# An encoder trunk on eight cores: neighbourhood scores computed two heads at a time, one piece later, with three weight buffers in freed token space

## The chip, the cores and the metric

The kernel runs on all eight cores of one Trainium2 chip (two dies of four cores). Each core computes 128 of the 1024 tokens of the output and needs no other core: the keys, values and states that it needs from other tokens it computes itself. The metric is the device time of one launch in microseconds (us), that of the slowest core; times of several runs are given as their median.

## The reference

One layer of a hybrid encoder, x of 1 x 1024 x 1024 in f32. After an adaLN-modulated RMSNorm one wide projection feeds three token mixers; their outputs are projected, gated and merged; an FFN follows.

```python
h = rmsnorm(x, norm1_w) * (1.0 + scale1) + shift1
p = h @ w_in
o_na = neighborhood_attention(na_q, na_k, na_v, na_rpb)   # 8 heads of 64, 16x64 grid, window 8x16
o_gla = gla_branch(...)      # bidirectional gated linear attention, 4 heads, key 64, value 128
o_hg = hgrn2_branch(...)     # the same recurrence, 4 heads, key 128, value 128
merged = sig(g_na) * (o_na @ w_proj_na) + sig(g_gla) * (o_gla @ w_proj_gla) + sig(g_hg) * (o_hg @ w_proj_hgrn)
x = x + gate1 * (merged @ w_out)
h = rmsnorm(x, norm2_w) * (1.0 + scale2) + shift2
x = x + gate2 * ((silu(h @ w_ffn_gate) * (h @ w_ffn_up)) @ w_ffn_down)
return rmsnorm(x, final_norm_w)
# neighbourhood attention: softmax(q k^T / 8 + bias, masked to the window) v
```

## The kernel before

**Pieces.** All weights pass through the core once, as a stream of 1 MB pieces. Piece p has units, each of which is one product into a PSUM bank (three in turn). The pieces in their order: 0 and 1 values of HGRN, 2 to 5 its gates, 6 low-rank, 7 to 10 keys and values of GLA, 11 to 13 queries, 14 and 15 keys and 16 and 17 values of the neighbourhood attention (P_NK, P_NV), 18 and 19 its queries (P_NQ), 20 to 23 output gates (P_G), 24 to 35 merge gates (P_GATE), 36 to 41 projections (P_PR), 42 to 45 P_OUT, 46 to 67 P_UP and 68 to 78 P_DN of the FFN. A weight w is split in two, HI (ScalarE, high_part, L942) and LO = w - HI (VectorE, low_part, L544), and a product is three fp32r matmuls (L601): HI x hi, LO x hi, HI x lo of the activations. HS holds the normalised tokens, 16 rows of 1024 with eight positions of 128 tokens each; position 3 is the core's own block.

**Buffers.** SLOT, BEFORE and SPLIT_AT are worked out ahead by a planner: each piece takes the slot that comes free first. Four slots are a ring; further ones (JOINS) open as other data is done with: two "spread" ones in HS after piece 17 (LAST_HS), two "keys", two "na", and so on. SyncE issues every transfer in one queue in stream order (L474 on), so a wait of one holds back all behind it. SPLIT_AT and LOW_AT say at which piece ScalarE and VectorE may split a later one; high_ahead and low_ahead bound it in the stretches listed in CRITICAL.

**The stage that the change touches.** After the last unit of piece 17 outputs() (L754 on) makes the recurrences' own-block outputs: for each of 8 heads one full-height matmul (L760) and two with QD and SS (L761, L762), which for heads 4 to 7 have 64 rows. ScalarE squares them out of PM and takes the root, VectorE scales them into O (head_norms). At piece 20 TensorE turns the attention's queries (NQTOK to NQ, L718), and from there on each piece p carries step k = p - NA_AT, in this order on TensorE: scores of head k into PG (L775, one head, 64 rows), turn of head k-1's probabilities (NS, through PM, L718), and at odd k from 3 the product with the values (L785, "PV"), two heads side by side in halves of columns. VectorE adds the bias and takes the maximum (L1509), negates it (L1512), makes a LO split, and scales by the reciprocal sum (L1518, L1519); ScalarE does exponential and row sum (L1129) and copies the turned probabilities to NPT (L1111). Semaphores: max_ready, p_exp, p_scaled, pt_ready, pv_done; pg_free and pm_free free the PSUM tiles PG and PM. Gates are evacuated raw (GG for the output gates, GATES for the merge gates), and ten steps in, ScalarE runs their sigmoids at once (L1217, L1219), after which VectorE multiplies O by them (head_gates, L1498) and TensorE turns O at OT0_AT, piece 32. The order of HI splits and exponentials on ScalarE is that of the code: evacuation, exponential, copy, then the next split.

Of the kernel before, what the change touches and what calls it, by code (L numbers as in the profile page):

```python
# [13 lines left out]
P = 128  # L14
# [6 lines left out]
RAWS = RING + 10  # L21
SPREAD = (RING, RING + 1)
# [73 lines left out]
def ring_no(p, u):  # L96
# [19 lines left out]
JOINS = [("spread", LAST_HS, P_GATE[-1]), ("keys", P_NV[1], NP), ("na", P_G[0] + 9, P_PR[-1]), ("bias", P_GATE[-1], NP),  # L116
         ("gates", P_PR[-1], NP)]
ROOM_OF = {RING + 2 * n + j: name for n, (name, _, _) in enumerate(JOINS) for j in range(2)}
UNTIL = {RING + 2 * n + j: until for n, (_, _, until) in enumerate(JOINS) for j in range(2)}

SLOT, BEFORE, NTH_LOAD = {}, {}, {}
# [5 lines left out]
_free += [(JOINS[(k - RING) // 2][1] + 1, k) for k in range(RING, RAWS)]  # L127
for _e in STREAM:
    _free = [f for f in _free if _e[0] != "w" or _e[1] <= UNTIL.get(f[1], NP)]
    _free.sort(key=lambda f: f[0])  # L130
    _at, _k = _free.pop(0)
    if _e[0] == "w":
        _from = max(_from, int(_at) if _at < 2 else math.ceil(_at))
# [23 lines left out]
def low_split(p):  # L157
# [5 lines left out]
    if p in P_UP + P_DN:  # L163
# [4 lines left out]

NTH_DVE = [sum(SLOT[("w", q)] == SLOT[("w", n)] and low_split(q) > 0 for q in range(1, n + 1)) for n in range(NP)]
NTH_POOL = [sum(SLOT[("w", q)] == SLOT[("w", n)] and low_split(q) < COLS and q not in RAW_ONLY for q in range(n + 1)) for n in range(NP)]  # L170
LOW_AT = [P_OUT[0] if n in P_UP[1:3] else P_NQ[0] if n == P_G[0] else min(a + 1, n) for n, a in enumerate(SPLIT_AT)]
# [3 lines left out]
           + [f"s{h}" for h in range(8)] + ["dn"])  # L175
PM_USES = ([f"kd{c}" for c in range(6)] + ["qt", "oa", "nq", "gt"] + [f"pt{h}" for h in range(8)] + ["ot0", "mt0", "mt1"]
# [13 lines left out]
NA_AT = P_G[0]  # L190
NQ_AT = NA_AT
GT_AT = NA_AT
NA_STEPS = 10
OT0_AT = NA_AT + NA_STEPS + 2
GATES_RAW = NA_AT + NA_STEPS - P_GATE[0]
# [8 lines left out]
def high_ahead(p):  # L204

    if p in P_OUT:
        return NP if p == P_OUT[0] else 0
    if p in P_PR:
        return NP
    return 2 if p in P_NQ else 3 if p >= NA_AT + NA_STEPS - 2 else 1  # L210


def low_ahead(p):

    if p in P_OUT:
        return P_UP[2] - P_OUT[0] if p == P_OUT[0] else 0
    return 3 if p in P_PR[:-1] else 0 if p == P_PR[-1] else 2 if p == P_NQ[0] or p >= NA_AT + NA_STEPS - 2 else 0
# [8 lines left out]
def build(nc, cvec, prm, cst, xt, xo, stream, lup, bias, nfin, nwb, out):  # L226
    ctx = ExitStack()
    with ctx:
# [9 lines left out]
        pg_done, pg_free = sem("pg_done"), sem("pg_free")  # L238
        pm_done, pm_free = sem("pm_done"), sem("pm_free")
# [79 lines left out]
        raw_place = [raw_at + k * COLS * 4 for k in range(RING)] + [chunk(0), chunk(7) + NAT * 4]  # L319
# [49 lines left out]
        NS = [at(f"NS{k}", wk + k * 3072, [P, NAT]) for k in range(2)]  # L369
        NPT = [at(f"NPT{k}", wk + (6144, 9216, 16384)[k], [P, NAT]) for k in range(3)]  # L370
        O = at("O", wk + 12288, [P, 8, P])
# [52 lines left out]
        PAIRS = [at(f"PAIR{j}", chunk(15) if j == 7 else chunk(j) + 1024, [P, 2, 256]) for j in range(8)]  # L424
        GATES, GG = PAIRS[0:6], PAIRS[6:8]
        BIAS = [at(f"BIAS{h}", chunk(8 + h) if h < 7 else ss_at, [P, NAT]) for h in range(8)]
# [13 lines left out]
        PM = ctx.enter_context(nc.psum_tensor("PM", [P, T], F32))  # L440
        gates_dr = nc.dram_tensor("gate_rows", [2, KD, P], F32).ap()
# [18 lines left out]
        def _(sp):  # L460
# [3 lines left out]
            for s, e in enumerate(STREAM):  # L464
# [8 lines left out]
                elif SLOT[e] in ROOM_OF:  # L473

                    name = ROOM_OF[SLOT[e]]
                    if name == "spread":
                        sp.wait_ge(unit_done, UNITS_TO[LAST_HS])
# [17 lines left out]
                if e == ("w", P_G[1]):  # L495

                    sp.wait_ge(unit_done, UNITS_TO[LAST_HS])
# [5 lines left out]
                if e[0] == "w" and P_G[1] <= e[1] < P_G[1] + 4:  # L503
                    j = e[1] - P_G[1]
                    if j == 3:
                        sp.wait_ge(pm_done, PM_AT["oa"] + 1)
                    for h in (2 * j, 2 * j + 1):
                        sp.dma_start(BIAS[h][:, :], bias[h]).then_inc(x_bias_ld[j], 16)
# [75 lines left out]
        def _(pe):  # L584
# [167 lines left out]
            def outputs():  # L752
                take_pm("oa")
                pe.wait_ge(sel_done, 2 * NL)  # L754
                pe.wait_ge(qd_ready, 2)
                pe.wait_ge(ss_ready, 6)
                pe.wait_ge(v_ready, 32)
                for h, (tile, rows) in enumerate(HEADS):
                    to = PM[:, head_cols(h)]
                    pe.matmul(to, A[:, PLACE[h], :], VO[:, h // 4, (h % 4) * P:(h % 4 + 1) * P], start=True, stop=False)  # L760
                    pe.matmul(to, QD[0][rows, tile, :], SS[rows, tile, 0, :], start=False, stop=False)  # L761
                    last = pe.matmul(to, QD[1][rows, tile, :], SS[rows, tile, 1, :], start=False, stop=True)  # L762
                last.then_inc(pm_done, 1)

            def attend(k):

                if k < 8:
# [5 lines left out]
                    rows = ROWS[k % 2]  # L773
                    for lo, hi in ((0, HALF), (HALF, NAT)):
                        last = pe.matmul(PG[:, lo:hi], NQ[rows, k // 2, :], NK[rows, k // 2, lo:hi], start=True, stop=True)  # L775
                    last.then_inc(pg_done, 1)
                if 1 <= k <= 8:
                    pe.wait_ge(p_scaled, k)
                    turn(f"pt{k - 1}", [NS[(k - 1) % 2][:, n * P:(n + 1) * P] for n in range(5)])
                if k >= 3 and k % 2:  # L780
                    pair = (k - 3) // 2
                    pe.wait_ge(pt_ready, 2 * pair + 2)
                    for n in range(5):
                        for h in (2 * pair, 2 * pair + 1):
                            last = pe.matmul(PV[ROWS[h % 2], pair * P:(pair + 1) * P], NV[:, n, h * 64:(h + 1) * 64],  # L785
                                             NPT[h % 3][:, n * P:(n + 1) * P], start=(n == 0), stop=(n == 4))
                    last.then_inc(pv_done, 1)
# [75 lines left out]
            for p in range(NP):  # L863
# [22 lines left out]
                if p == NQ_AT:  # L886
                    pe.wait_ge(nqtok_ready, 2)
                    turn("nq", [NQTOK[:, n * P:(n + 1) * P] for n in range(4)])
                if NA_AT <= p < NA_AT + NA_STEPS:
                    attend(p - NA_AT)  # L890
                if p == GT_AT:

                    take_pm("gt")
                    pe.wait_ge(ada_used, NADA - len(ADA_PE))
                    pe.transpose(PM[0:KD, 0:P], MOD[:, 16:24], IDENT)
                    pe.transpose(PM[0:KD, P:2 * P], MOD[:, 40:48], IDENT).then_inc(pm_done, 1)
# [30 lines left out]
        def _(act):  # L927
# [196 lines left out]
            def attend(k):  # L1124
                if k == 0:
                    high_part(P_G[2])
                if k < 8:
                    act.wait_ge(max_ready, k + 1)
                    own(act, F(NS[k % 2][:, :], NS[k % 2][:, :], ACT.Exp, bias=SM[:, 18 + k % 2:19 + k % 2],  # L1129
                               accum_out=SM[:, 24 + k:25 + k]), p_exp)  # L1130
                if 1 <= k <= 8:
                    if k >= 4:
                        act.wait_ge(pv_done, (k - 4) // 2 + 1)
                    turned(f"pt{k - 1}", NPT[(k - 1) % 3][:, :], pt_ready)
                    act.sem_inc(pm_free, 1)

# [693 lines left out]
```

## Time and profile before

| | us |
|---|---|
| median of 2 runs | 578.36 (577.31 to 579.42) |
| the profiled execution | 577.83 |
| its span, slowest core (core 1) | 576.0 |
| spans of the eight cores | 571.4 to 576.0 |
| busy: TensorE, VectorE, ScalarE | 552.1, 406.9, 317.7 |
| mean granted TensorE clock, core 1 | 0.960 of full speed |

The span runs from the first to the last instruction of the core; the profiled execution took 1.8 us more. A busy time is the sum over an engine's instructions. Granted clock 1.0 is 2.4 GHz.

### The profile page before, as it was taken

How to read it: one execution, taken by the hardware profiler on the slowest of the kernel's cores; microseconds unless marked ns; L12 is line 12 of the kernel's file. 1: busy time of each engine (PE TensorE's matmuls, PEld its weight loads, DVE VectorE, ACT ScalarE, POOL GpSimd, SP SyncE). 2: the span in 40 equal slices, each digit the busy share in tenths (PEclk: the TensorE clock that was granted, in tenths of full speed). 3: DMA queues.
4: the chain of work that ended last, by engine and by line, in shares of the span. 5: the costliest groups of instructions: out<-in, count | busy, mean ns of one | idle time of the engine just before them, and what ended most of it. 6: DMA issues, size and time to landing. Idle time of an engine off the chain costs nothing.

```text
span 576.0 us, 9273 instructions; the slowest of 8 cores (571.4 to 576.0 us)
## 1 busy us (share of the span) xinstructions
PE 552.1 (96%) x3700; PEld 485.6 (84%) x3700; DVE 406.9 (71%) x633; ACT 317.7 (55%) x412; POOL 15.2 (3%) x18
## 2 busy tenths in 40 slices
PE   4999999999999999999999999999999899999994
PEld 1377998888868897999999998888988799999883
DVE  3386855998775664795878557777795578888863
ACT  4633553332225843847644268868972577777741
POOL 0000000000000000001322000000000000000000
PEclk9999999999999999999999999999999888888887
DMA  8986777621231505425210269999899999999600
GB/s 234 338 263 240 250 253 229 209 84 34 76 146 41 217 9 211 147 84 220 75 42 34 74 215 318 325 309 329 303 303 333 345 308 338 330 328 328 229 0 36
DMA packets 21938, 117.88 MB, mean 205 GB/s; under 512 B 2168, under 2 KB 6664, under 8 KB 9096
## 3 DMA queue, kind: packets, MB, share of 16 engines
q1 hardware_dynamic: 21896, 117.30, 61.3%
q8 instruction: 29, 0.48, 0.3%
q14 instruction: 13, 0.11, 0.1%
HBM read 116.76 MB, written 0.53 MB: 204 GB/s over the span
## 4 chain that ended last, share of the span: by engine, by line
PE 81%; DVE 6%; ACT 5%; DMA 5%; issue 2%; SPq 0%; ACTq 0%; DVEq 0%
PE BANK L601 58%; PE PG L704 6%; DMA XT<-in_xt 3%; PE PG L731 2%; PE PM L718 2%; DMA RAW<-in_stream 2%; ACT HI L942 2%; PE PG L748 2%; PE PG L775 2%; PE BANK L660 1%; DVE XT L1323 1%; PE BANK L678 1%; DVE LO L544 1%; PE PG L797 1%; PE PM L918 1%
## 5 line engine op out<-in xcount | busy, mean ns | idle before, releaser
L544 DVE TENSOR_TENSOR LO<-RAW,HI 128x2048 fp32r<-128x2048 f32 x72 | 162.1, 2258 | 21.9 <-ACT HI L942 20.7
L601 PE MATMUL BANK<-HI,HS 128*128 128x256 f32 x880 | 162.1, 286 | 1.6 <-DVE LO L544 1.2
L942 ACT ACTIVATE HI<-RAW 128x2048 fp32r<-128x2048 f32 x72 | 136.1, 1893 | 28.1 <-DMA RAW<-in_stream 16.3
L601 PEld LDWEIGHTS BANK<-HI,HS 128*128 128x128 f32 x880 | 137.0, 192 | 4.8 <-issue 2.4
L601 PE MATMUL BANK<-LO,HS 128*128 128x256 f32 x440 | 124.4, 283 | 0.0
L601 PE MATMUL BANK<-HS,HI 128*128 128x512 f32 (+1 forms) x384 | 110.8, 366 | 0.0
L601 PEld LDWEIGHTS BANK<-LO,HS 128*128 128x128 f32 x440 | 84.3, 192 | 0.0
L601 PEld LDWEIGHTS BANK<-HS,HI 128*128 128x128 f32 x384 | 69.7, 188 | 10.3 <-issue 0.2
L601 PE MATMUL BANK<-HS,LO 128*128 128x512 f32 (+1 forms) x192 | 69.6, 362 | 0.0
L1292 DVE CUSTOM_DVE_ANT_0 RAW<-RAW,CB 128x1024 f32<-128x1024 f32 x36 | 44.1, 1224 | 27.3 <-DMA RAW<-in_stream 26.2
L601 PE MATMUL BANK<-HI,H2H 128*128 128x256 f32 x168 | 52.7, 314 | 0.0
L601 PE MATMUL BANK<-HI,H2L 128*128 128x256 f32 x168 | 50.7, 302 | 0.0
L601 PE MATMUL BANK<-LO,H2H 128*128 128x256 f32 x168 | 50.7, 302 | 0.0
L601 PEld LDWEIGHTS BANK<-HS,LO 128*128 128x128 f32 x192 | 36.1, 188 | 4.7
L601 PEld LDWEIGHTS BANK<-HI,H2L 128*128 128x128 f32 x168 | 36.6, 218 | 0.0
L601 PEld LDWEIGHTS BANK<-HI,H2H 128*128 128x128 f32 x168 | 36.5, 218 | 0.0
L601 PEld LDWEIGHTS BANK<-LO,H2H 128*128 128x128 f32 x168 | 36.5, 218 | 0.0
L564 POOL TENSOR_TENSOR XB<-PXO 128x384 f32<-128x384 f32 x14 | 15.0, 1091 | 299.3 <-DVE QD L1463 263.4
L1033 ACT ACTIVATE FB<-BANK 128x512 f32<-128x512 f32 x8 | 4.8, 598 | 30.5 <-PE BANK L601 15.3
L1365 DVE TENSOR_TENSOR_SCAN PX<-FB,CK 128x128 f32<-128x128 f32 x42 | 17.9, 425 | 5.2 <-ACT FB L1103 3.8
L704 PE MATMUL PG<-HI,UH 128*128 128x512 f32 x44 | 19.3, 439 | 0.0
L1014 ACT ACTIVATE V<-BANK 128x256 f32<-128x256 f32 x16 | 6.2, 385 | 23.6 <-PE BANK L601 18.8
(273 smaller groups left out, 798.5 us busy)
## 6 DMA issues: line engine op xcount, KB each, us to landing
RAW<-in_stream SPq DMA_DIRECT2D x100, 1024.0 KB, 9.6
XT<-in_xt SPq DMA_DIRECT2D x4, 1024.0 KB, 13.0
BIAS<-in_bias SPq DMA_DIRECT2D x8, 320.0 KB, 9.8
RAW<-in_stream SPq DMA_DIRECT2D x2, 512.0 KB, 5.7
G<-gate_rows SPq DMA_DIRECT2D x2, 512.0 KB, 12.2
CSTG<-in_cst SPq DMA_DIRECT2D x1, 640.0 KB, 6.0
CB<-in_c SPq DMA_DIRECT2D x1, 512.0 KB, 5.6
XO<-in_xo SPq DMA_DIRECT2D x1, 512.0 KB, 12.1
```

What stands on the lines that cost most here:

```text
L544: ins = engine.tensor_tensor(part(LO, k, *c), part(RAW, k, *c), high_cols(p, *c).bitcast(F32), ALU.subtract)
L564: tell(engine.tensor_tensor(level_half(l, d, half), v[:, :, :, c], r[:, :, :, c], ALU.subtract), diff_ready[d])
L601: last = pe.matmul(to, l, r, start=(k == 0 and m == 0), stop=(k == n - 1 and m == 2))
L704: last = pe.matmul(PG[:, h * HALF:(h + 1) * HALF], l[:, t, :], wt(k, h * HALF, HALF)[r], start=(t == 0 and m == 0), stop=(t == KF - 1 and ...
L718: last = pe.transpose(PM[:, n * P:(n + 1) * P], src, IDENT)
L731: last = pe.matmul(PG[rows, d * P:(d + 1) * P], KDT[:, n, rows], (VA if d == 0 else V)[:, n, cols], start=(m == 0), stop=(m == len(ns) - 1))
L748: return pe.matmul(PG[:, head_cols(h)], XB[2 * l % 4][rows, tile, :], XB[2 * l % 4 + 1][rows, tile, :], start=True, stop=True)
L775: last = pe.matmul(PG[:, lo:hi], NQ[rows, k // 2, :], NK[rows, k // 2, lo:hi], start=True, stop=True)
L942: F(high_cols(p, 0, width), part(RAW, k, 0, width), ACT.Copy).then_inc(hi_done, 1)
L1014: ins = F(V[:, OTHER.index(pos), cols], to[:, 0:256], ACT.Copy)
L1292: step(dve.tensor_tensor_reduce(w, w, CB[:, :], 1.0, 0.0, ALU.mult, ALU.add, MOD[:, to:to + 1]))
L1365: step(dve.tensor_tensor_scan(PX[:, n, 1:], FB[:, pos * P:(pos + 1) * P], ONES, 1.0, ALU.mult, ALU.mult))
```

## The change

Three groups of edits. **Attention**: scores of two heads are issued together at even k, the even head into PG, the odd one into PM; a step's order on TensorE is now turn, PV, scores; PV comes at k = 4, 6, 8, 9; steps begin at piece 21 (NA_AT), while queries are still turned at piece 20, together with two small transposes of the gates of the residual that had a step of their own; NPT has four buffers; VectorE takes both heads' sums before the first scaling. outputs() issues heads 4 and 5, and 6 and 7, in groups. **Buffers**: the two spread slots lie at positions 6 and 7 and open after piece 10 (P_GV1), a third at positions 4 and 5 opens after piece 17; biases and gates are laid out over freed positions of HS, three of eight biases load after piece 10. **Order**: LO splits of pieces 22 to 28 may come one place earlier; ScalarE places a step's HI split between the copy and the exponentials; the raw gates' sigmoids come at piece 28, behind the last exponential, and merge gates from piece 28 on are evacuated through a sigmoid; splits may run three (HI) and two (LO) ahead from piece 28.

```diff
-JOINS = [("spread", LAST_HS, P_GATE[-1]), ("keys", P_NV[1], NP), ("na", P_G[0] + 9, P_PR[-1]), ("bias", P_GATE[-1], NP),
-         ("gates", P_PR[-1], NP)]
+JOINS = [("spread", P_GV1, P_GATE[-1], 2), ("third", P_NV[1] - 0.1, P_GATE[-1], 1), ("keys", P_NV[1], NP, 2),
+         ("na", P_G[0] + 10, P_PR[-1], 2), ("bias", P_GATE[-1], NP, 2), ("gates", P_PR[-1], NP, 2)]
...
-LOW_AT = [P_OUT[0] if n in P_UP[1:3] else P_NQ[0] if n == P_G[0] else min(a + 1, n) for n, a in enumerate(SPLIT_AT)]
+LOW_AT = [P_OUT[0] if n in P_UP[1:3] else P_NQ[0] if n in P_G[0:2] else a if P_G[2] <= n <= P_GATE[4] else min(a + 1, n) for n, a in enumerate(SPLIT_AT)]
...
-NA_AT = P_G[0]
-NQ_AT = NA_AT
-GT_AT = NA_AT
+NQ_AT = P_G[0]
+NA_AT = NQ_AT + 1
 NA_STEPS = 10
-OT0_AT = NA_AT + NA_STEPS + 2
-GATES_RAW = NA_AT + NA_STEPS - P_GATE[0]
+PV_AT = [4, 6, 8, 9]
+OT0_AT = NA_AT + NA_STEPS + 1
+SIGMOIDS_AT = NA_AT + 7
+GATES_RAW = SIGMOIDS_AT - P_GATE[0]
...
-    return 2 if p in P_NQ else 3 if p >= NA_AT + NA_STEPS - 2 else 1
+    return 3 if p in P_NQ or p >= NA_AT + NA_STEPS - 3 else 1
...
-    return 3 if p in P_PR[:-1] else 0 if p == P_PR[-1] else 2 if p == P_NQ[0] or p >= NA_AT + NA_STEPS - 2 else 0
+    return 3 if p in P_PR[:-1] or p == P_NQ[0] else 0 if p == P_PR[-1] else 2 if p >= NA_AT + NA_STEPS - 3 else 0
...
+        BIAS = [GONE[:, r:r + 5, q * P:(q + 1) * P] for r, q in ((0, 0), (5, 0), (10, 0), (0, 1), (6, 1), (0, 2), (6, 2))]
...
                     if name == "spread":
+                        sp.wait_ge(unit_done, UNITS_TO[P_GV1])
+                    if name == "third":
                         sp.wait_ge(unit_done, UNITS_TO[LAST_HS])
...
+                for group in ((0,), (1,), (2,), (3,), (4, 5), (6, 7)):
+                    heads = [(PM[:, head_cols(h)], h) + HEADS[h] for h in group]
+                    for to, h, tile, rows in heads:
+                        pe.matmul(to, A[:, PLACE[h], :], VO[:, h // 4, (h % 4) * P:(h % 4 + 1) * P], start=True, stop=False)
+                    for d in range(2):
+                        for to, h, tile, rows in heads:
...
-                if k < 8:
+                if 1 <= k <= 8:
+                    pe.wait_ge(p_scaled, k)
+                    if k % 2:
+                        pe.wait_ge(pg_free, PG_AT[f"s{k - 1}"] + 1)
+                    turn(f"pt{k - 1}", [NS[(k - 1) % 2][:, n * P:(n + 1) * P] for n in range(5)])
+                if k in PV_AT:
+                    pair = PV_AT.index(k)
+                    pe.wait_ge(pt_ready, 2 * pair + 2)
...
+                if k < 8 and k % 2 == 0:
                     take_pg(f"s{k}")
...
+                    pe.wait_ge(pm_free, PM_AT[f"pt{k - 1}" if k else "nq"] + 1)
                     for lo, hi in ((0, HALF), (HALF, NAT)):
-                        last = pe.matmul(PG[:, lo:hi], NQ[rows, k // 2, :], NK[rows, k // 2, lo:hi], start=True, stop=True)
-                    last.then_inc(pg_done, 1)
-                if 1 <= k <= 8:
-                if k >= 3 and k % 2:
-                    pair = (k - 3) // 2
...
+                        for m in range(2):
+                            last = pe.matmul(SCORES[m][:, lo:hi], NQ[ROWS[m], k // 2, :], NK[ROWS[m], k // 2, lo:hi],
+                                             start=True, stop=True)
+                            if hi == NAT:
+                                last.then_inc(pg_done if m else even_done, 1)
...
                 if p == NQ_AT:
                     pe.wait_ge(nqtok_ready, 2)
+                    pe.wait_ge(ada_used, NADA - len(ADA_PE))
+                    take_pm("nq")
+                    pe.transpose(PM[0:KD, HALF:HALF + P], MOD[:, 16:24], IDENT)
+                    pe.transpose(PM[0:KD, HALF + P:HALF + 2 * P], MOD[:, 40:48], IDENT)
                     turn("nq", [NQTOK[:, n * P:(n + 1) * P] for n in range(4)])
...
-            def attend(k):
-                if k == 0:
-                    high_part(P_G[2])
...
+            def turned_scores(k):
...
+                    if k >= 5:
...
+            def exponentials(k):
+                if k < 8 and k % 2 == 0:
+                    for h in (k, k + 1):
+                        act.wait_ge(max_ready, h + 1)
+                        own(act, F(NS[h % 2][:, :], NS[h % 2][:, :], ACT.Exp, bias=SM[:, 18 + h % 2:19 + h % 2],
+                                   accum_out=SM[:, 24 + h:25 + h]), p_exp)
...
                     turned("nq", NQ[:, :, :], nq_ready)
+                    own(act, F(GT[:, :], PM[0:KD, HALF:HALF + 2 * P], ACT.Copy), gt_ready)
...
-                    assert p != NA_AT or high == P_G[2]
-                    attend(p - NA_AT)
-                    high += p == NA_AT
...
-                if p == NA_AT + NA_STEPS - 1:
+                    turned_scores(p - NA_AT)
+                    if high < NP and SPLIT_AT[high] <= p:
+                        high_part(high)
+                        high += 1
+                    exponentials(p - NA_AT)
+                if p == SIGMOIDS_AT:
...
-                    if k % 2 == 0:
+                    m = k % 2
+                    if m == 0:
+                        dve.wait_ge(even_done, k // 2 + 1)
                         dve.wait_ge(x_bias_ld[k // 2], 48)
+                    else:
+                        dve.wait_ge(pg_done, PG_AT[f"s{k - 1}"])
...
+                    if m:
+                        dve.sem_inc(pg_free, 1)
...
-                if NA_AT <= p < NA_AT + NA_STEPS:
-                    attend(p - NA_AT)
-                if p == NA_AT + 6:
+                if NA_AT <= p < NA_AT + 8:
+                    k = p - NA_AT
+                    if k % 2:
+                        normalise(k)
+                    else:
+                        attend(k)
+                        attend(k + 1)
+                        normalise(k)
+                if p == NA_AT + 3:
                     head_gates(g_ready, 4, og_ready)
...
-                if NA_AT <= p < NA_AT + 8:
-                    normalise(p - NA_AT)
-                if p == NA_AT + NA_STEPS - 1:
+                if p == SIGMOIDS_AT + 1:
                     head_gates(sigg_ready, 2, o_ready)
```

Left out above: names and addresses that follow from it (ROOM_OF, BIAS_AT, GONE, three-dimensional views of NS, BIAS, GATES and GG), and the removed forms of what is shown new.

## Rows read from the trace of the kernel before

**Rows 1.** The page: busy time per engine; granted clock in 40 slices

```profile
PE 552.1 (96%) x3700; PEld 485.6 (84%) x3700; DVE 406.9 (71%) x633; ACT 317.7 (55%) x412; POOL 15.2 (3%) x18
...
PEclk9999999999999999999999999999999888888887
```

**Rows 2.** Stretches: length, busy us per engine, clock, DMA share, GB/s

```profile
351.57:411.15 59.58, 56.98 (x448) 49.31 (x447) 45.38 (x58) 48.05 (x59) 0.00 (x0) 1.00 0.97 323
...
463.80:533.30 69.50, 69.50 (x525) 69.47 (x524) 57.28 (x61) 51.48 (x62) 0.00 (x0) 0.82 0.99 330
...
68.60:118.90 50.30, 50.30 (x312) 45.58 (x313) 36.64 (x80) 20.59 (x32) 0.00 (x0) 1.00 0.65 210
...
408.18:411.15 2.97, 2.97 (x24) 2.97 (x25) 2.76 (x2) 2.63 (x5) 0.00 (x0) 1.00 0.95 342
480.01:483.31 3.30, 3.30 (x27) 3.30 (x27) 2.78 (x3) 2.48 (x3) 0.00 (x0) 0.81 0.96 338
```

**Rows 3.** TensorE's timeline, step k=3: start, us, line, tile

```profile
367.17 1.34 PE L775 MATMUL PG<-NK,NQ 64*128 64x512 f32 x4
368.44 0.77 PE L718 MATMUL PM<-CK,NS 128*128 128x128 f32 x5
369.14 1.31 PE L785 MATMUL PV<-NPT,NV 128*64 128x128 f32 x20
370.38 0.51 PE L601 MATMUL BANK<-HI,HS 128*128 128x256 f32 x2
...
373.45 1.12 PE L775 MATMUL PG<-NK,NQ 64*128 64x512 f32 x2
```

**Rows 4.** Base scores (stretches, tile PG); states (timeline), half and full

```profile
272.30:273.19 0.89, 0.89 (x8) 0.86 (x8) 0.00 (x0) 0.00 (x0) 1.00 0.18 74
273.28:273.92 0.64, 0.64 (x9) 0.52 (x8) 0.00 (x0) 0.00 (x0) 1.00 0.00 0
...
219.89 1.70 PE L731 MATMUL PG<-V,KDT 128*64 128x128 f32 x28
...
125.85 1.73 PE L731 MATMUL PG<-V,KDT 128*128 128x128 f32 x14
```

**Rows 5.** TensorE's timeline in outputs(), heads 4 and 5

```profile
339.02 0.48 PE L761 MATMUL PM<-SS,QD 64*128 64x128 f32 x2
339.35 0.38 PE L762 MATMUL PM<-SS,QD 64*128 64x128 f32 x2
...
340.08 0.49 PE L761 MATMUL PM<-SS,QD 64*128 64x128 f32 x2
```

**Rows 6.** TensorE's timeline, stops: in brackets idle us and releaser

```profile
352.97 1.31 PE L775 MATMUL PG<-NK,NQ 64*128 64x512 f32 x4 [0.80 <-issue]
...
391.58 0.77 PE L718 MATMUL PM<-CK,NS 128*128 128x128 f32 x5 [0.83 <-DVE NS L1519]
...
408.18 0.39 PE L601 MATMUL BANK<-HI,HS 128*128 128x256 f32 x1 [0.93 <-DVE LO L544]
```

**Rows 7.** VectorE's timeline: sums, LO split, scaling

```profile
354.32 0.82 DVE L1509 CUSTOM_DVE_ANT_0 NS<-PG,BIAS 128x640 f32<-128x640 f32 x1 [0.83 <-PE PG L775]
...
355.49 2.29 DVE L544 TENSOR_TENSOR LO<-RAW,HI 128x2048 fp32r<-128x2048 f32 x1
357.70 0.16 DVE L1518 RECIPROCAL SM<-SM 128x1 f32<-128x1 f32 x1
357.89 0.55 DVE L1519 TENSOR_SCALAR NS<-NS,SM 128x640 f32<-128x640 f32 x1
```

**Rows 8.** ScalarE's timeline: table, HI of piece 23, exponential, copy

```profile
354.98 1.28 ACT L1129 ACT_TABLE_LOAD   x1
...
358.58 1.92 ACT L942 ACTIVATE HI<-RAW 128x2048 fp32r<-128x2048 f32 x1 [0.98 <-DMA RAW<-in_stream]
...
360.89 0.83 ACT L1129 ACTIVATE NS<-NS,SM 128x640 f32<-128x640 f32 x1
...
361.84 0.70 ACT L1111 ACTIVATE NPT<-PM 128x640 f32<-128x640 f32 x1
```

## What the change does to the time

> **What bounds the kernel now.** I read the shares of each engine first: TensorE is busy 552.1 of 576.0 us, the next engine 406.9 [rows 1]. So time is won only where TensorE issues fewer passes or stands still less. A cut by stages comes next [rows 2]. From 351.57 to 411.15 us, the attention stage (pieces 21 to 32 with the steps k = 0 to 9 between them), TensorE is busy 56.98 of 59.58 us at full clock; VectorE and ScalarE have slack on the sum (45.4 and 48.1 us), and the DMA share is 0.97. From 463.80 on, in the FFN, TensorE is busy all of 69.50 us, but at a granted clock of 0.82. Loads are saturated in both, yet only the first pieces of the stage feel it: ScalarE waits 0.98 us for the landing of piece 23 [rows 8], and TensorE nowhere waits on a load itself.
>
> One step of the old stage, read from the starts in TensorE's timeline: scores of one head 367.17 to 368.44, 1.27 us; turn 0.70; PV 1.24; piece 24 from 370.38 to 373.45 [rows 3]. A step with no PV is the same without its 1.24 and with a turn of about 0.5. A piece between turns is 2.97 us [rows 2]. TensorE's stops in the stage are three: 0.80 before the first scores (they wait for NQ), 0.83 before the turn of head 6, 0.93 before piece 32, whose LO split VectorE makes only after it waited for the sigmoids [rows 6].
>
> **The change, part by part.**
>
> *Scores in pairs.* Both heads of a pair use 64 rows of the array each, the even head rows 0 to 63, the odd one 64 to 127, and write different PSUM tiles. The trace has such neighbours: in the base scores eight full-height matmuls take from 272.30 to 273.28, 0.98 us, and the eight 64-row ones after them 0.64, two switches of shape included [rows 4]. The states show the same for halves of columns: 28 matmuls in 1.70 us for the paired tile, 14 in 1.73 for a full one [rows 4]. So a pair costs what one head did, 1.27 us, and four passes of 1.27 go: **-5.1 us**. If the 512-column passes overlapped only in part, a pair would cost up to 2.4 us (twice 1.27 without one switch); the rows support the low end. Turns and PV keep their counts, in another order: fewer changes of shape, about 0.1 us each (the 0.77 against about 0.5 of a turn ahead of PV [rows 3]), some 0.6 us in all.
>
> *outputs() in groups.* Today a head on half the rows costs 340.08 - 339.02 = 1.06 us with its switches [rows 5], four of them 4.2. After, a group of two costs the full-height part (about 0.64) and the paired part, 0.64 as in the base scores: 1.28, two groups 2.6. **-1.6 us**. All is on TensorE's path, as no other wait stands there.
>
> *One piece later.* The turn of NQ now lies one piece ahead of the first scores, which covers ScalarE's copy: the stop of 0.80 goes. The two small transposes are merged into this step and cost as before. The early end of outputs() (1.6) moves squares, root and norms by the same amount, so PM is free just as the turn wants it.
>
> *New waits inside a pair.* Take S as the start of a pair's scores. VectorE gets them at S+1.35 (352.97 to 354.32 [rows 6, 7]); add, maximum and negation take 1.17 a head (354.32 to 355.49 [rows 7]), so the heads are ready at S+2.5 and S+3.7; an exponential takes 0.95 (360.89 to 361.84 [rows 8]); reciprocal and scaling 0.74 (357.70 to 358.44 [rows 7]). VectorE runs both heads' sums ahead of the first scaling, so the first head is scaled at S+4.45. TensorE is there at S+1.27+2.97 = 4.24: a stop of about 0.25, three times (k = 3, 5, 7). In the first pair ScalarE has the HI split (1.92) and the load of the exponential's table (1.28 [rows 8]) ahead of it, with its evacuation S+0.4 to S+3.65, so scaling ends at S+5.4: a stop of 1.15. At k = 2 the second score tile lies in PM, where head 1 has just been turned, and no PV covers ScalarE's copy of 0.70 and the hand-overs: 1.05. At k = 4 and 6 PV (1.24) covers it. At k = 8 VectorE has two LO splits of 2.29 between the two scalings (pieces 29 and 30, the second because splits may run ahead from piece 28 on): the last head is scaled at S+4.45+4.6+0.75 = 9.8, TensorE wants it at S+4.5+0.5+2.97 = 7.95: 1.9. The last PV waits some 0.2 for a copy that now stands behind four sigmoids and a HI split. Sum of the new stops: 0.75 + 1.15 + 1.05 + 1.9 + 0.2 = **+5.05 us**.
>
> *Sigmoids behind the last exponential, splits one place ahead.* VectorE's wait for them comes at piece 29 and no longer ahead of a split that TensorE needs next; piece 31 is split at about S+12, needed at S+15. With the head gates earlier, the stops of 0.83 and 0.93 go as well: the three old stops are **-2.6 us**. The table loads stay at their number.
>
> *Three buffers between tokens, biases.* Pieces 15, 16, 20 and 21 get slots that open when piece 10 is done and no longer queue behind a slot of the ring; three of eight biases leave with them. That takes some 3 MB out of the stretch after 336 us, in which transfers are saturated. The wait of 0.98 on a landing [rows 8] goes, but TensorE did not stand for it, so I book nothing. The queue's new waits (unit_done of pieces 10 and 17, oa) are all met early. Two transfers now follow piece 14's at once; were it 2 us later, VectorE's split would come level with TensorE: 0 to 0.5 us, booked 0. The biases are read in rows of 128 elements; a slower transfer has several us of slack, VectorE's add at most 0.3 us a head more.
>
> **The sum.** Stage, built from its pieces: 12 x 2.97 + 4 x 1.27 + 0.6 (transposes and NQ) + 4.6 (eight turns) + 5.0 (four PV) + 5.05 = 56.0 against 59.58 now: -3.6. With outputs(): -5.2. FFN and projections are bound by TensorE's own passes and stay. The profiled execution took 577.83 us (span 576.0, 1.8 around it), the median of the runs is 578.36, so the profiled one stands 0.5 below. 577.83 - 5.2 = 572.6, and on the median **573.1 us**, 0.9% faster.
>
> **A rule against the change.** The granted clock is full through 50.30 us of unbroken work on pieces of v (TensorE 50.30 busy, [rows 2]), and falls to 0.81 only in the FFN, where a piece takes 3.30 us instead of 2.97 [rows 2], 11% more. The Trainium skill, TensorE: Matmul & The Clock Gate (Part 1, on the peak-current limiter), states that dense matmuls on three or more cores of a die bring it to 13/16 of its clock within some 5 to 20 us and hold it there. By that rule a denser attention stage would be a candidate for an earlier fall; the 50.30 us at full clock speak against it, the fall in the FFN for it. It is rival three.
>
> **The rivals.**
> 1. *The pair is not a pair*: scores of two heads run one after the other. Then 4 x 1.1 us and the 1.6 of outputs() come back, and every chain of a pair ends about 1.1 later against a cover that is 1.1 longer: 573.1 + 6.0 = 579. Against it: [rows 4]. 9%.
> 2. *The new waits eat the gain*: ScalarE's HI split stands ahead of the exponentials and waits for its landing, VectorE's sums take 0.3 us longer a head, so each pair stops 1 us more: 573.1 + 4 = 577. For it: ScalarE already waits for VectorE here and for one landing [rows 8]; against it: loads are some 3 MB ahead. 13%.
> 3. *The clock falls early* (slower). The stretch from 463.80 on has 0.82 nearly from its start [rows 2]. If the paired stage drew the clock down at 353 us already, 111 us of passes would cost 11% more, +12: 585. The gain is lost if the fall comes more than 47 us early (5.2 / 0.11), before about 417. 3%.
> 4. *The new stops don't appear* since the profile's order of VectorE is looser than I have it: 573.1 - 4 = 569. 12%.
>
> Forecast itself: 63%, from 571 to 576.
>
> **How the numbers follow.** Two per cent, 11.6 us, is about what a measurement of this kernel can tell from no change. All cases lie within it. The lower end is the stage with none of the new stops, 573.1 - 5.05 = 568; the upper is the unpaired case, 579. Faster by over 2% needs more than all new stops and old passes together: 3%. Slower by over 2%, above 589.9, needs more than the third rival's price: 2%.
>
> **What would show it.** Scores (SCORES as PG and PM) in four blocks of about 1.3 us with both heads in each; outputs() some 1.6 us shorter; TensorE idle ahead of the first turn, of the second pair's scores and of the last turn, on VectorE's scaling, ScalarE's copy and VectorE's scaling; no idle time ahead of piece 32; the FFN with the same 3.3 us a piece. I am wrong if a pair takes 2.4 us, if a stop of more than 2 us stands in each pair, or if the clock is below 1.0 ahead of the projections.

## The result, and the profile after

The changed kernel takes 571.57 us (median of 11 runs, 570.91 to 572.65 but for one of 627.11), the kernel before beside it 576.81 (10 runs). The ratio is **0.9903, 95% interval 0.9887 to 0.9919**: 0.9% faster, within the 2% that I had called no change. The profiled execution took 570.36 us against 577.83.

The page after, for [rows 1]: TensorE's busy time falls by 8.8 us. The clock row has one 8 fewer: the slice of before from 446 to 461 us held 3.4 us at half clock in its core 1 (457.2 to 460.6), right behind a stop of 1.94 us. The profile after lacks it, and that makes the two spans differ by more (7.4 us) than the medians do (5.2 us).

```profile
PE 543.3 (96%) x3700; PEld 480.0 (84%) x3700; DVE 406.6 (72%) x633; ACT 318.1 (56%) x411; POOL 15.2 (3%) x18
...
PEclk9999999999999999999999999999999988888887
```

The stretches that answer to [rows 2] (columns as there; core 7): the attention stage takes 56.16 us where it took 59.58, the FFN 69.35 for 69.50 at the same clock.

```profile
350.39:406.55 56.16, 51.95 (x448) 46.87 (x446) 44.64 (x57) 47.38 (x57) 0.00 (x0) 1.00 0.95 301
...
456.55:525.90 69.35, 69.35 (x527) 69.32 (x525) 57.77 (x62) 51.90 (x63) 0.00 (x0) 0.82 1.00 333
```

TensorE's timeline in outputs(), for [rows 5]: now heads 4 and 5 together, then 6 and 7; all of it from 336.50 to 341.65, 5.15 us, where it was 336.03 to 342.83, 6.80.

```profile
339.72 0.71 PE L780 MATMUL PM<-SS,QD 64*128 64x128 f32 x8
340.36 0.71 PE L777 MATMUL PM<-VO,A 128*128 128x128 f32 x4
341.01 0.71 PE L780 MATMUL PM<-SS,QD 64*128 64x128 f32 x8
341.65 0.51 PE L617 MATMUL BANK<-HI,HS 128*128 128x256 f32 x2
```

TensorE's timeline at a pair of scores, for [rows 3]: PG (rows 0 to 63) and PM (rows 64 to 127) start at the same hundredth, and the pair takes 354.01 to 355.29, 1.28 us, as one head did.

```profile
354.01 0.69 PE L807 MATMUL PG<-NK,NQ 64*128 64x512 f32 x1
354.01 0.69 PE L807 MATMUL PM<-NK,NQ 64*128 64x512 f32 x1
354.54 0.59 PE L807 MATMUL PG<-NK,NQ 64*128 64x512 f32 x1
354.55 0.59 PE L807 MATMUL PM<-NK,NQ 64*128 64x512 f32 x1
...
355.29 0.39 PE L617 MATMUL BANK<-HI,HS 128*128 128x256 f32 x1
```

TensorE's stops in the stage, for [rows 6]. The three old ones are gone; four new ones are over 0.3 us.

```profile
359.74 0.76 PE L734 MATMUL PM<-CK,NS 128*128 128x128 f32 x5 [1.32 <-DVE NS L1543]
...
364.85 0.66 PE L807 MATMUL PG<-NK,NQ 64*128 64x512 f32 x1 [0.93 <-ACTq L1150]
...
391.07 0.50 PE L617 MATMUL BANK<-HI,HS 128*128 128x256 f32 x2 [1.43 <-DVE LO L560]
...
399.45 0.33 PE L795 MATMUL PV<-NPT,NV 128*64 128x128 f32 x2 [0.41 <-ACT NPT L1132]
```

VectorE's timeline, for [rows 7]: after the scaling of head 6 it makes two LO splits, of pieces 29 and 30, ahead of the reciprocal of head 7.

```profile
388.26 0.55 DVE L1543 TENSOR_SCALAR NS<-NS,SM 128x640 f32<-128x640 f32 x1
388.73 4.49 DVE L560 TENSOR_TENSOR LO<-RAW,HI 128x2048 fp32r<-128x2048 f32 x2
393.13 0.16 DVE L1542 RECIPROCAL SM<-SM 128x1 f32<-128x1 f32 x1
```

ScalarE's timeline, for [rows 8]: in the first pair HI split, table and exponential in a row; at the end of the stage HI split, the sigmoid's table, an evacuation, and only then the copy of a turned head.

```profile
354.68 1.91 ACT L963 ACTIVATE HI<-RAW 128x2048 fp32r<-128x2048 f32 x1 [0.18 <-ACT GONE L1097]
356.61 1.28 ACT L1156 ACT_TABLE_LOAD   x1
357.91 0.83 ACT L1156 ACTIVATE NS<-NS,SM 128x640 f32<-128x640 f32 x1
...
389.08 1.91 ACT L963 ACTIVATE HI<-RAW 128x2048 fp32r<-128x2048 f32 x1
391.01 1.28 ACT L1100 ACT_TABLE_LOAD   x1
392.30 0.39 ACT L1100 ACTIVATE GONE<-BANK 128x256 f32<-128x256 f32 x1
392.86 0.71 ACT L1132 ACTIVATE NPT<-PM 128x640 f32<-128x640 f32 x1 [0.17 <-ACT GONE L1100]
```

### The profile page after: what moved, and what is told of

Same layout as the page of the kernel before. It is cut to its first block, busy times and chain, and to the rows that moved or that the text cites. A ratio compares the mean times of both kernels' runs of the same rounds, so it can differ in the third digit from the quotient of the medians.

```text
span 568.6 us, 9270 instructions; the slowest of 8 cores (566.0 to 568.6 us)
## 1 busy us (share of the span) xinstructions
PE 543.3 (96%) x3700; PEld 480.0 (84%) x3700; DVE 406.6 (72%) x633; ACT 318.1 (56%) x411; POOL 15.2 (3%) x18
## 4 chain that ended last, share of the span: by engine, by line
PE 83%; DMA 5%; ACT 5%; DVE 5%; issue 1%; SPq 0%; DVEq 0%; ACTq 0%
PE BANK L617 61%; PE PG L720 6%; DMA XT<-in_xt 3%; PE PG L747 2%; PE PM L734 2%; DMA RAW<-in_stream 2%; PE PG L764 2%; ACT HI L963 1%; PE BANK L676 1%; DVE XT L1344 1%; PE BANK L694 1%; PE PV L795 1%; PE PG L807 1%; PE PG L820 1%; PE BANK L856 1%
```

## The experiments

There were twelve runs, four on each of three chips (the changed kernel and the one with late slots ran twice). There the clock of the FFN was 0.81 in some pairs of cores and full in others, changing from run to run, whichever kernel ran; on one chip some pairs also held 0.81 for about 158 us elsewhere. So I compare cores of the same mean clock, at full clock unless said: mean span of the one kernel's cores less that of the other's, with a 95% interval from drawing whole runs again. By this measure the changed kernel is 5.2 us [4.8 to 5.5] and 5.3 [5.1 to 5.5] shorter than the kernel before on two chips, and 5.0 and 4.9 on cores with the FFN at 0.81. Beside it stands the **stage by starts**: from the turn of the queries to the first matmul of the projections, 65.65 us in every core of the changed kernel that has full clock there, within 0.02 (69.45 to 70.17 in the eight cores of the kernel before).

**The changed kernel again**, twice.

> The changed kernel itself, as the yardstick of the three kernels that run with it on the same chip. Theory: the ratio to the kernel before is again about 0.990, and the attention stage, from the first matmul of piece 21 to that of the projections, takes about 56.2 us where TensorE's clock is full, whatever the clock does in the FFN.

> The changed kernel, as the yardstick of the three kernels beside it. Theory: cores at the same clock are 5.0 to 5.6 us shorter than those of the kernel before.

Medians 570.53 and 570.49 us against 575.52 and 575.45 for the kernel before; for the first, the ratio is 0.9888 [0.9836, 0.9939].

**outputs() one by one.**

```diff
-                for group in ((0,), (1,), (2,), (3,), (4, 5), (6, 7)):
+                for group in ((0,), (1,), (2,), (3,), (4,), (5,), (6,), (7,)):
```

> The changed kernel with outputs() issuing heads 4 to 7 one by one again; everything else as changed. Theory (neighbours on the two halves of the array's rows run at the same time): outputs() is back from 5.15 to 6.8 us (336.03 to 342.83 before, 336.50 to 341.65 after), so the whole loses 1.6 us, the ratio to the kernel before goes from 0.990 to about 0.993, and nothing downstream takes the loss back, since no other wait stands there. Rival (the gain of outputs() came from fewer changes of shape only, or is given back at the next wait, that of the turn of NQ for PM): outputs() no longer than 5.6 us, or the turn of NQ starts at the same time, ratio 0.990.

TensorE's timeline (core 3) has outputs() from 336.24 to 343.04, 6.80 us again; a head on half the rows takes 340.93 - 339.87 = 1.06:

```profile
339.87 0.49 PE L777 MATMUL PM<-VO,A 128*128 128x128 f32 x2
340.29 0.71 PE L780 MATMUL PM<-SS,QD 64*128 64x128 f32 x4
340.93 0.49 PE L777 MATMUL PM<-VO,A 128*128 128x128 f32 x2
```

It is 4.3 us [4.0 to 4.6] shorter than the kernel before, and 1.4 us [1.0 to 1.7] longer than the next kernel, whose trace is that of the changed one. The stage stays at 65.65. So the gain of outputs() is kept to the end within the interval: theory. Most of it is overlap and not fewer changes of shape: the eight 64-row matmuls of two heads take 340.36 - 339.72 = 0.64 us in the changed kernel, as long as the four of one head here (340.29 to 340.93).

**One head, then the other.**

```diff
-                    for lo, hi in ((0, HALF), (HALF, NAT)):
-                        for m in range(2):
+                    for m in range(2):
+                        for lo, hi in ((0, HALF), (HALF, NAT)):
```

> The changed kernel with the four score matmuls of a pair in another order: both column halves of the even head, then both of the odd one (the tiles PG and PM stay as they are). Theory A (the engine overlaps only neighbours on different halves of the rows, in the order in which they are issued; a matmul that follows one on its own rows waits for it and holds back those behind it): the second and third of the four still overlap, the first and the last stand alone, so a pair takes about 3/4 of twice 1.27, some 1.9 us, and four pairs cost 2.5 us more than the 1.28 each of the changed kernel; the odd head's scaling then also comes 0.6 later. Total 2.5 to 4.5 us, ratio to before 0.995 to 0.998. Theory B (each half of the rows has a queue of its own): a pair stays at 1.28 and nothing changes, ratio 0.990. Rival (no overlap at all without alternation): 2.4 a pair, +4.5 us or more.

TensorE's timeline, core 2: PM's first pass starts 0.01 us behind PG's first and well ahead of PG's second, although all of PG's matmuls are issued before it.

```profile
354.18 0.69 PE L807 MATMUL PG<-NK,NQ 64*128 64x512 f32 x1
354.19 0.69 PE L807 MATMUL PM<-NK,NQ 64*128 64x512 f32 x1
354.71 0.59 PE L807 MATMUL PG<-NK,NQ 64*128 64x512 f32 x1
```

A pair takes 1.28 us (354.18 to 355.46), the stage 65.65, the whole 5.6 us [5.2 to 6.0] less than before. My theory A fell, B holds: in these traces the two halves of the rows proceed on their own, and the alternating order of the change is not what makes the pair.

**Spread slots open late.**

```diff
-JOINS = [("spread", P_GV1, P_GATE[-1], 2), ...
+JOINS = [("spread", LAST_HS, P_GATE[-1], 2), ...
```

> The changed kernel with the two spread slots opening after piece 17, as before the change, and no longer after piece 10: pieces 15 and 16 go back into the ring and pieces 21 to 25 move up by slots. Theory (TensorE waits for no load in the attention stage, the early buffers gain nothing by themselves): 0 to 0.5 us, ratio 0.990 to 0.991; the landings of pieces 23 to 33 come some us later, but TensorE's stops stay those of the splits and scalings. Rival (the new order only works since loads are some 10 us earlier; with pieces 23 on landing as late as before, ScalarE's HI split, which now stands ahead of the exponentials, waits for its landing in each pair): a stop of about 1 us more in each of two to four pairs, +2 to +4 us, ratio 0.994 to 0.997.

The edit goes through the planner: pieces 15 and 16 and all from 20 on take other slots, and the biases of heads 3 to 7 load two pieces earlier in the stream. It came out 5.9 us [5.4 to 6.4] longer than the kernel of the last experiment, as long as the kernel before (0.3 us [-0.1 to 0.7] longer). ScalarE's timeline (core 2): it waits for the landing of piece 21 ahead of the squares of outputs(), then for that of piece 22 ahead of the queries' last evacuation.

```profile
342.95 1.91 ACT L963 ACTIVATE HI<-RAW 128x2048 fp32r<-128x2048 f32 x1 [3.58 <-DMA RAW<-in_stream]
...
351.85 1.91 ACT L963 ACTIVATE HI<-RAW 128x2048 fp32r<-128x2048 f32 x1 [1.91 <-DMA RAW<-in_stream]
353.66 0.37 ACT L1093 ACTIVATE NQTOK<-BANK 128x256 f32<-128x256 f32 x1
```

TensorE's timeline, and two stretches of it, show what that costs: a stop of 3.6 us, and then matmuls at a granted clock of 0.50 until 359.5, where they ran at 1.00 ahead of the stop.

```profile
354.08 0.37 PE L913 MATMUL PM<-CK,MOD 128*8 128x128 f32 x1 [3.57 <-ACT NQTOK L1093]
```

```profile
345.00:350.00 5.00, 5.00 (x45) 5.00 (x43) 2.59 (x3) 4.66 (x19) 0.00 (x0) 1.00 0.93 223
355.18:359.16 3.98, 3.98 (x20) 3.98 (x19) 2.20 (x2) 3.09 (x4) 0.00 (x0) 0.50 0.97 290
```

Both my theory (0 to 0.5) and my rival (stops in each pair, 2 to 4) fell: the place is ahead of the first scores, and the sum is larger. The next two runs repeat it, and put part of the splits back as well.

> The kernel with the two spread slots opening late once more. In its first run TensorE stood 3.6 us ahead of the turn of the queries at 350.5 (ScalarE waited 3.6 us for the landing of piece 21 ahead of the squares of outputs(), then 1.9 for that of piece 22) and its clock was halved for the 3.4 to 6.9 us behind it, so that it was about as long as the kernel before. Theory (the early slots are what the new order of splits stands on): the same again, 4 to 6 us longer than the changed kernel on cores at the same clock, and the half clock behind the stop again. Rival (the late landing was that of one disturbed run): within 1 us of the changed kernel.

> The late spread slots again, and with them the splits at the queries as they were before the change: ScalarE splits up to piece 20, no longer 21, ahead of the squares of outputs(), and there are two pieces of HI splits ahead at the queries, not three, and two of LO. Theory (the slots by themselves are worth nothing; only the order that waits for them needs them): the stop at 350 goes, its half clock too, and the kernel is within 1.5 us of the changed one, with at most small stops from pieces 22 and 23, whose landings at 351.8 and 355.9 are still 3 us ahead of their use. Rival (ScalarE also waits for pieces 22 and 23 inside the first pair, where its split stands ahead of the exponentials): the first pair stops 2 us more, 2 to 4 us longer than the changed kernel.

```diff
-    return 3 if p in P_NQ or p >= NA_AT + NA_STEPS - 3 else 1
+    return 2 if p in P_NQ else 3 if p >= NA_AT + NA_STEPS - 3 else 1
...
-    return 3 if p in P_PR[:-1] or p == P_NQ[0] else 0 if p == P_PR[-1] else 2 if p >= NA_AT + NA_STEPS - 3 else 0
+    return 3 if p in P_PR[:-1] else 0 if p == P_PR[-1] else 2 if p == P_NQ[0] or p >= NA_AT + NA_STEPS - 3 else 0
...
-                        while high <= P_G[1]:
+                        while high <= P_G[0]:
```

The first: 6.0 us [5.6 to 6.3] longer than the changed kernel. The second: 6.0 us [5.7 to 6.3], so the milder order doesn't save it; the stop moves to the first scores (core 5, with one of 1.17 ahead of piece 21), where ScalarE's copy of NQ stands behind the HI splits of pieces 22 and 23, each waiting for its landing (2.30 and 2.65 us). Its half clock follows too, at 359.8. TensorE's timeline, then ScalarE's:

```profile
359.01 0.66 PE L807 MATMUL PG<-NK,NQ 64*128 64x512 f32 x1 [4.17 <-ACTq L1227]
```

```profile
355.52 1.91 ACT L963 ACTIVATE HI<-RAW 128x2048 fp32r<-128x2048 f32 x1 [2.65 <-DMA RAW<-in_stream]
...
357.82 0.60 ACT L1132 ACTIVATE NQ<-PM 128x512 f32<-128x512 f32 x1
```

This is not the order of the kernel before, where the copy of NQ came ahead of both splits; here is ScalarE's timeline in its core 1, the copy and then the split of piece 22:

```profile
352.27 0.60 ACT L1111 ACTIVATE NQ<-PM 128x512 f32<-128x512 f32 x1
353.05 1.91 ACT L942 ACTIVATE HI<-RAW 128x2048 fp32r<-128x2048 f32 x1 [0.18 <-ACT NQ L1111]
```

Both kernels with late slots are also 0.7 us longer than the kernel before ([0.3 to 1.0] and [0.4 to 1.0]). So this order of splits needs the loads ahead: with late slots its whole gain is gone. That the slots by themselves are worth 6 us is not shown. Two kernels that would tell did not run: late slots with both splits behind the copy of NQ, and the kernel before with early slots.

**LO splits of pieces 29 and 30 one place earlier.**

```diff
-... else a if P_G[2] <= n <= P_GATE[4] else min(a + 1, n) ...
+... else a if P_G[2] <= n <= P_GATE[6] else min(a + 1, n) ...
```

> The changed kernel with the LO splits of pieces 29 and 30 allowed one place earlier, as those of pieces 22 to 28 are. In the changed kernel TensorE stands 1.4 to 1.6 us ahead of piece 29, whose LO split VectorE begins at 388.73 behind the scaling of a head. Theory (the stop before piece 29 is only the first of two that stand behind each other): the stop before piece 29 goes, but ScalarE's chain (table, copy, sigmoids, HI split, copy of the last turned head at 398.7) stays where it is, and TensorE stands as much longer ahead of the last product with the values, now 0.5: gain 0 to 0.3 us, ratio 0.990. Rival (the stop is the only thing late there): 1.6 us less, ratio 0.9875.

0.4 us [0.0 to 0.8] less by the spans, nothing by the stage (65.65). TensorE's timeline (core 2) has no stop ahead of piece 29, but these two:

```profile
393.34 0.74 PE L734 MATMUL PM<-CK,NS 128*128 128x128 f32 x5 [1.26 <-ACTq L1150]
...
399.03 1.20 PE L795 MATMUL PV<-NPT,NV 128*64 128x128 f32 x18 [0.65 <-ACT NPT L1132]
```

The first, which I had not named, waits for PM, which the copy of head 6's turn holds until 393.15. That copy stands behind the HI split, the sigmoid's table and an evacuation, as in the changed kernel. The bound there is ScalarE's chain. The next three kernels take pieces out of it and out of that of the first pair.

```diff
# f: table of the exponential earlier
                     own(act, F(GT[:, :], PM[0:KD, HALF:HALF + 2 * P], ACT.Copy), gt_ready)
+                    preload(ACT.Exp)
# h: the edit of LOW_AT above, and
-GATES_RAW = SIGMOIDS_AT - P_GATE[0]
+GATES_RAW = 6
...
-                if p == SIGMOIDS_AT:
+                if p == SIGMOIDS_AT + 1:
...
-                if p == SIGMOIDS_AT + 1:
+                if p == SIGMOIDS_AT + 2:
# i: both. k: i, and the merge gates' sigmoids apart
+                if p == SIGMOIDS_AT + 5:
                     for j in range(GATES_RAW // 2):
```

> The changed kernel with the table of the exponential loaded right after ScalarE's copy of the gates of the residual, at about 352.8 us, where ScalarE stands idle for 1.3 us, and no longer behind the HI split of the first pair. Theory (the first turn waits for ScalarE's chain of evacuation, HI split, table, exponential): both exponentials come 1.28 us earlier, the stop of 1.4 ahead of the first turn shrinks to about 0.2, 1.2 us less (0.2%). Rival (the chain is VectorE's: add and maximum of two heads, then the scaling): at most 0.3 us.

> The changed kernel with the LO splits of pieces 29 and 30 one place earlier, six merge gates evacuated raw instead of four, and the sigmoids one piece later, at piece 29, behind the copy of the last turned head. With the earlier splits alone TensorE's stop only moved, from piece 29 to the last turn (1.3 us, for the release of PM) and the last product with the values (0.7 instead of 0.4). Theory (what is late there is ScalarE's chain: HI split 1.9, sigmoid's table 1.28 ahead of an evacuation, copy 0.7): without the table and the four sigmoids in it, both stops go, and the step from the turn of head 6 to the end of the last product takes 9.8 to 10.3 us instead of 11.8; 1.5 to 2 us less. Rival (the sigmoids are now late for the turn of O at piece 32, or the HI split of piece 33 is): the time comes back as a stop ahead of piece 32 or 33, gain under 0.5.

> The two edits together: earlier table of the exponential, and sigmoids behind the last copy with the LO splits of 29 and 30 earlier. Theory: they sit on different stops and add up, 2.7 to 3.2 us less than the changed kernel, ratio to the kernel before about 0.985. Rival (one takes up what the other frees, since loads are saturated and pieces then land too late): no more than the better one of the two, under 2 us.

> The kernel with both edits (table earlier; splits 29 and 30 earlier and the sigmoids behind the last copy), and the sigmoids of the six raw merge gates, 1.96 us of ScalarE, four pieces later still, at piece 33; those of the output gates stay. With both edits TensorE still stands 1.0 us ahead of pieces 33 and 34, whose HI split begins at 399.7 behind all five sigmoids. Theory: the HI split comes 1.9 us earlier, both stops go, and the 1.96 us find slack at piece 33 (a piece takes TensorE 2.9 and ScalarE 2.35): 0.7 to 1.0 us less than with both edits, 3.5 to 3.9 less than the changed kernel, ratio to the kernel before about 0.984. Rival (ScalarE has no such slack; the sigmoids only move the stop to pieces 35 or 36): 0 to 0.3 us.

| kernel | against the changed one | stage by starts |
|---|---|---|
| f, table earlier | -1.4 [-1.8, -1.0] | 64.56 |
| h, sigmoids behind the copy | -1.6 [-2.1, -1.2] | 64.46 |
| i, both | -2.8 [-3.2, -2.5] | 63.36 |
| k, merge sigmoids later still | -2.5 [-2.7, -2.3] | 62.42 |

In f (core 3) the table stands in ScalarE's idle time, and the first turn waits 0.22:

```profile
352.53 1.28 ACT L1165 ACT_TABLE_LOAD   x1
...
356.45 0.81 ACT L1156 ACTIVATE NS<-NS,SM 128x640 f32<-128x640 f32 x1
```

```profile
358.26 0.77 PE L734 MATMUL PM<-CK,NS 128*128 128x128 f32 x5 [0.22 <-DVE NS L1544]
```

In h (core 3) the stretch from the turn of head 6, 388.48, to the end of the last product, 398.16, takes 9.7 us, where d took 11.8. Of the 2.1 won, 0.95 comes back, nearly all as the last stop below. It is ahead of piece 35, whose first matmul is one piece (2.97 us) ahead of the projections at 414.47; the expectation of k puts it at pieces 33 and 34. VectorE's LO split of piece 35 begins at 409.16, behind those of 33 and 34 and the low part of the turned O; they are late since the HI split of piece 33 (399.71) stands behind the sigmoids.

```profile
392.61 1.31 PE L795 MATMUL PV<-NPT,NV 128*64 128x128 f32 x20
396.92 1.31 PE L795 MATMUL PV<-NPT,NV 128*64 128x128 f32 x20
...
411.50 0.50 PE L617 MATMUL BANK<-HI,HS 128*128 128x256 f32 x2 [0.70 <-DVE LO L560]
```

f and h add up in i, as the theory had it: median 567.57 us against 575.52, and on cores at the same clock 8.0 us [7.7 to 8.2] less than the kernel before, a ratio of 0.986. **It beats both kernels.** In k the stage is 0.9 us shorter again, but from the turn of the queries to the matmul that normalises the residual (L939) it takes 98.15 us where i takes 98.28 (core 3 of each): 0.8 is given back inside the projections, 0.6 of it ahead of their fourth piece (424.08, behind VectorE's LO split). In size its rival (0 to 0.3 us) holds, though it had named pieces 35 and 36. The median is 566.66 against 575.45 and 7.8 us [7.6 to 8.0] less than before, the same as i. On cores with the FFN at 0.81, k is 3.5 us [2.9 to 4.1] below the changed kernel and i 2.8 [2.4 to 3.2]; from ten such cores of k I don't call that a difference.

## Why the prediction was right, and where a step of it missed

The forecast was 573.1 us and -5.2; measured were 571.57, and -5.2 between the medians. The 1.5 us between 573.1 and 571.57 are the base: 578.36 was the median of two runs of the kernel before, 576.81 is that of ten.

- **Scores in pairs**: booked at 1.27 a pair, measured 1.28, four times. The first rival (no pair, 579) is out, and by the second experiment more firmly than by the neighbours of [rows 4] that it rested on.
- **outputs()**: booked -1.6, measured 6.80 - 5.15 = 1.65, and lost again (1.4 [1.0 to 1.7]) when undone.
- **The stage's sum**: 56.0 booked, 56.16 measured (-3.4 against the 59.58 of before). All three old stops went, as booked. The parts as told, -5.1 - 0.6 - 2.6 + 5.05, come to -3.25 and not to the -3.6 of the built sum, so 0.35 us of the forecast hang on the way of adding up.
- **The new stops**: 5.05 booked. By the starts of the timeline (the bracketed idle time is some 0.1 to 0.25 less, as the end of a matmul is modelled) they are 1.5 (booked 1.15), 1.2 (1.05), 0.15 to 0.3 three times (0.25 each), 1.6 to 1.7 (1.9), 0.5 (0.2): some 5.3 to 5.5. The fourth rival (no new stops, 569) is out.
- **The step that failed** is "at k = 8 VectorE has two LO splits between the two scalings ...: 1.9" as a stop of the last turn. VectorE did just that (388.73, 4.49 us, the last head scaled at 393.88). But TensorE stood already ahead of piece 29, at 389.4, for the first of these two splits, until 391.07; by the last turn, 394.04, the scaling was done. The size was near because one chain of VectorE set both; the place was wrong because I had checked when the second split was needed and not the first. That ScalarE's chain, which I had not booked at the last turn, is just as late is luck of the case: with the splits moved (d) TensorE stands 1.26 us there and nothing is won.
- **The first stop and the last product** were undersized by 0.3 each: both lie at the end of ScalarE's chain, where hand-overs of about 0.2 us each (0.17 and 0.18 in ScalarE's timeline above) add up that I had not booked. That these account for all of the 0.3 is an inference.
- **Buffers booked at 0** is right only as a term of this sum. TensorE did not stand for a landing before [rows 8], but the new order of splits stands on the early slots: without them 6 us come back. Piece 14 (0 to 0.5, booked 0) landed at 260.31, its LO split ended at 264.64, ahead of the first matmul that reads it at 265.2: no stop. VectorE's add takes 0.82 us as before, not up to 0.3 more. The second rival (577) did not come. It feared the right thing in the wrong place: with late loads ScalarE does wait for landings ahead of what TensorE needs, but before the first scores and not in each pair, and that costs 6 us, not 4.
- **Unbooked**: 0.5 us between the turn of O and the first matmul of the projections went too (411.15 to 421.15 before, 406.55 to 416.05 after; a stop of 0.23 ahead of piece 35 is gone), on the good side of the sum. Behind it nothing was won: from there to the matmul that normalises the residual the eight cores take 35.3 us on average, before and after.
- **The clock** (third rival, 585): full through the paired stage in all eight cores of the profile after. It falls with the FFN, not at a point in time: after, at 459.5 to 461.1 where the FFN's pieces begin at 454.1 to 456.6; before, at 465.4 to 467.5 with the FFN from 460.0 to 463.8. In the kernel i it comes at 458.7 to 459.6, with the FFN from 452.5 to 453.5. The Trainium skill (TensorE: Matmul & The Clock Gate, Part 1) states that dense matmuls on three cores of a die bring 13/16 of the clock within about 5 to 20 us. The level agrees, 0.81; the time doesn't: some 450 us of matmuls on all eight cores run at full clock first.

## What to carry to other kernels

Two products that use half the rows of TensorE each cost one here, where they went to different halves and different PSUM tiles; the order of issue among them did not matter. When the bound engine gives back passes, ask which chain of another engine ends next, and follow it to its first consumer, not to its last. A stop removed there (d) moved to the next place until the chain itself was shorter (h). A buffer that hides nothing today can be what a new order stands on: undo it alone before calling it worthless, and remember that what comes back is the need of the new order, not the worth of the buffer in the old one. Look for table loads that fit in idle time just ahead of the chain (f, 1.4 us for one instruction).

## What the runs showed of the hardware that I had not expected

**A stop can cost most of its length again.** In the first run with late slots, TensorE's 3.6 us of idleness were followed by a granted clock of 0.50 from 352.6 to 359.5 (core 2), of which it worked 5.4 us, at half speed: 2.7 us more on top of the stop. The same program's other cores had 3.4 or 6.9 us of it. Stops of 1.3 to 1.8 us in the changed kernel had none behind them. The length of the stop alone does not decide it in these traces: behind the 1.94 us in core 1 of the profile before, the clock was 0.50 for 3.4 us; behind 3.35 us in core 5 of the repeated run with late slots (ending at 352.83) it stayed full, and fell for 3.4 us only behind a stop of 1.97 at 364.6.

**Pairs of cores of one run differ in the FFN.** One run of the changed kernel (each core's span and mean clock): the same instructions, 12 us apart.

```profile
core 0: 568.5 us, clock 0.964
core 1: 567.2 us, clock 0.963
...
core 4: 555.7 us, clock 0.996
core 5: 554.8 us, clock 0.998
```

In core 4 the stretch 470.00 to 473.30 has a granted clock of 1.00, in core 0 of 0.81:

```profile
470.00:473.30 3.30, 3.30 (x31) 3.30 (x31) 3.14 (x4) 2.59 (x4) 0.00 (x0) 1.00 0.99 340
```

```profile
470.00:473.30 3.30, 3.30 (x27) 3.30 (x27) 2.75 (x3) 2.44 (x3) 0.00 (x0) 0.81 1.01 360
```

Nor does a die go as one: in the run of h, cores 0 and 1 had a mean clock of 0.963 and cores 2 and 3, of the same die, 0.997 and 0.998. What decides is open; the 12 us are over twice the gain of the change, which is why the comparisons above take cores of one clock.
